# Stages that hand over 128 tokens at a time, in a kernel of two transformer blocks

## The chip, the core and the metric

The kernel runs on one core of a Trainium2 chip. The metric is device time in microseconds (us) for one execution. Three runs of the kernel before took 1229.35, 1230.10 and 1230.11 us, median 1230.1.

## The reference

256 tokens of width 1024, all in float32, go through two blocks, one after the other.

```python
# first block: h = layer_norm(x); then for each of two layers
h = layer_norm(ALPHA * h + mix @ w_o, ln1_g, ln1_b)        # attention and Fourier mixing
h = layer_norm(ALPHA * h + swiglu(h, w_gu, w_down), ln2_g, ln2_b)
# swiglu: (silu(h @ w_gate) * (h @ w_up)) @ w_down, inner width 2816
# second block: mod = silu(c) @ w_ada + b_ada, 9 vectors of 1024 (shift, scale, gate of three sublayers)
u = rmsnorm(h, g) * (1 + scale) + shift
h = h + 0.5 * gate * swiglu_2(u, ...)    # FFN
h = h + gate * mixer(u, ...)             # convolution and stick-breaking attention, merged
h = h + 0.5 * gate * swiglu_2(u, ...)    # FFN
out = rmsnorm(h, final_g)
```

## The kernel before

**Weights.** All weights stream as 184 chunks of 128 x 2048 numbers through three slots. Each chunk is split into two fp32r parts: ScalarE rounds it (`w_hi`, L802), VectorE subtracts (`w_lo`, L1114). The input of a stage is split in the same way (`x_hi`, `x_lo`), and a product is three passes, hi x hi, hi x lo, lo x hi, added in one PSUM bank (`passes`, L410 to L419; L418 is its matmul). SyncE loads the next chunk into a slot when its `w_lo` is ready.

**The order.** Each engine has its own instruction list, written out by hand; semaphores tie them, and an engine never passes a waiting instruction. A semaphore is waited for with its count, so `acc_ready` f+1 means its (f+1)-th increment.

**FFN.** It takes 33 chunks: 11 gate, 11 up, 11 down. On TensorE the order is gate n, up n, down n-1 (`ffn`, `gate_up`, `ffn_down`). Gate and up go to banks 0 and 1, weights stationary and 256 tokens moving, 16 groups of three matmuls in a chunk. Down accumulates into the four banks 4 to 7 (`to_residual`; two banks for each half of the tokens), 24 matmuls of 512 columns. The last down chunk finishes bank after bank. ScalarE takes `silu` of gate, VectorE multiplies by up, both make `hid_hi` and `hid_lo`.

**Modulation.** While the first three FFNs run, VectorE also computes c_act * w_ada for one sublayer, in eight tiles of 384 columns (`ada_tile`, L1227 and L1230), one at the end of each loop step, behind `hidden_lo`, which waits for the down chunk of that step, and a split. The 128 partitions are then summed by TensorE: the 1024 gate columns with a matrix of ones in fp32r (`sum_gates`, L534) before the last down chunk, the 2048 shift and scale columns in fp32 with one moving column each (`sum_shifts`, L542) after it. `keep_gates` and `keep_shifts` add the biases.

**Between two stages.** VectorE adds the four banks to `h` with statistics (`layer_residual`, L1143, L1130) or gates them first (`gated_residual`, L1159, L1163, squares on ScalarE, L820). GpSimd takes the power -0.5 (`inverse_root`, L338). VectorE scales all four quarters to `z` (`layer_scaled`, L1152, or `rms_scaled`, L1178), TensorE transposes them (`transposes`, L493), ScalarE applies gain and shift in eight calls (`input_full`, L810), and VectorE makes `x_hi` and `x_lo` in eight pairs (`input_split`, L1185, L1187). Then the next products begin, tile by tile. Meanwhile GpSimd computes `h = z * gain + shift` for the residual of a LayerNorm stage (`residual_stream`, L353, L358).

## Time and profile before

| | |
|---|---|
| median of three runs | 1230.1 us |
| profiled execution | 1230.18 us |
| its span, first to last instruction | 1228.5 us |
| mean granted TensorE clock | 0.981 |
| TensorE busy | 1174.2 us (96%) |
| VectorE busy | 812.7 us (66%) |
| ScalarE busy | 559.5 us (46%) |
| GpSimd busy | 115.0 us (9%) |

A row of a timeline gives the start in us, the duration, engine and line, the operation, output and inputs with their shapes, how many were merged (x), and in brackets the idle time of the engine before it and who ended it. A matmul's duration holds its way through the array, so the distance of two starts is what one costs. An fp32 matmul leaves two records, an fp32r matmul one. PEclk is the granted clock as a share of the full one.

### The profile page before, as it was taken

Reading aid. Unit: us, or ns where it says so; the run is one execution under the profiler, and the core shown is the slowest. Engines: PE = TensorE matmul, PEld = TensorE weight load, DVE = VectorE, ACT = ScalarE, POOL = GpSimd, SP = SyncE. Lnnn points to the kernel's source line nnn. Section 1 sums busy time; section 2 is a strip of 40 time slices with the busy share of each in tenths; the row PEclk is TensorE's granted clock in tenths of the full one; section 3 lists DMA queues with packets and bytes.
Section 4 is the critical chain, followed back from the end, with each engine's and each line's share of the span. In section 5 each row is a group of like instructions: output and inputs, shape, how many; then the busy total and the mean of one; then the engine's idle time right before and its main releaser. Section 6 shows DMA issues by size and latency. Waiting matters only on the chain.

```text
span 1228.5 us, 20207 instructions
## 1 busy us (share of the span) xinstructions
PE 1174.2 (96%) x8020; PEld 1077.2 (88%) x8020; DVE 812.7 (66%) x1040; ACT 559.5 (46%) x650; POOL 115.0 (9%) x99
## 2 busy tenths in 40 slices
PE   5999999999899999999969999999999998999997
PEld 4887999999787799999969999988989997999996
DVE  6486867777857586777785677766467477444444
ACT  4483543343457354334344434335695435433432
POOL 3300700000330070000010000000000000000000
PEclk8999999999999999999979999998999999999999
DMA  9612477775361257777535666754424543555540
GB/s 365 225 69 103 174 266 296 275 288 206 124 220 70 103 182 266 287 278 293 201 134 213 242 254 265 291 191 161 168 82 149 194 154 149 201 182 176 199 171 35
DMA packets 34852, 242.68 MB, mean 198 GB/s; under 512 B 3793, under 2 KB 5217, under 8 KB 8177
## 3 DMA queue, kind: packets, MB, share of 16 engines
q1 hardware_dynamic: 27792, 196.03, 43.1%
q0 software_dynamic: 5520, 45.17, 10.0%
q10 hardware_dynamic: 1488, 0.76, 0.2%
q8 instruction: 37, 0.61, 0.2%
q14 instruction: 15, 0.11, 0.0%
HBM read 240.90 MB, written 1.05 MB: 197 GB/s over the span
## 4 chain that ended last, share of the span: by engine, by line
PE 79%; DVE 10%; ACT 5%; issue 4%; DMA 1%; SPq 0%; POOL 0%; DVEq 0%; ACTq 0%
PE bank L418 74%; ACT w_hi L802 2%; DVE x_lo L1187 1%; PE bank L493 1%; DVE w_lo L1114 1%; DVE work L1230 1%; PE bank L581 1%; DVE small L1130 1%; DMA raw<-stream 1%; DVE h L1143 1%; DVE x_hi L1185 1%; DVE h L1163 1%; DVE z L1159 1%; PE bank L558 1%; PE bank L571 1%
## 5 line engine op out<-in xcount | busy, mean ns | idle before, releaser
L1114 DVE TENSOR_TENSOR w_lo<-raw,w_hi 128x2048 fp32r<-128x2048 f32 x184 | 431.9, 2354 | 225.8 <-ACT w_hi L802 225.7
L418 PE MATMUL bank<-x_hi,w_hi 128*128 128x256 f32 x1824 | 519.5, 285 | 4.7 <-DVE w_lo L1114 2.3
L418 PE MATMUL bank<-x_lo,w_hi 128*128 128x256 f32 x1824 | 516.1, 283 | 0.0
L418 PE MATMUL bank<-x_hi,w_lo 128*128 128x256 f32 x1824 | 516.0, 283 | 0.0
L802 ACT ACTIVATE w_hi<-raw 128x2048 fp32r<-128x2048 f32 x184 | 350.8, 1908 | 181.3 <-PE bank L418 175.9
L418 PEld LDWEIGHTS bank<-x_hi,w_hi 128*128 128x128 f32 x1824 | 349.7, 192 | 11.2 <-issue 4.8
L418 PEld LDWEIGHTS bank<-x_lo,w_hi 128*128 128x128 f32 x1824 | 349.9, 192 | 1.8
L418 PEld LDWEIGHTS bank<-x_hi,w_lo 128*128 128x128 f32 x1824 | 349.9, 192 | 0.0
L418 PE MATMUL bank<-w_hi,hid_hi 128*128 128x512 f32 x352 | 139.3, 396 | 2.1 <-DVE hid_lo L1218 2.1
L418 PE MATMUL bank<-w_lo,hid_hi 128*128 128x512 f32 x352 | 139.0, 395 | 0.0
L418 PE MATMUL bank<-w_hi,hid_lo 128*128 128x512 f32 x352 | 139.0, 395 | 0.0
L1230 DVE SCALAR_TENSOR_TENSOR work<-work,c_act 128x384 f32 x168 | 103.9, 619 | 5.9
L832 ACT ACTIVATE hid_hi<-work 128x512 fp32r<-128x512 f32 x44 | 27.7, 630 | 151.2 <-PE bank L418 134.8
L1218 DVE TENSOR_TENSOR hid_lo<-work,hid_hi 128x512 fp32r<-128x512 f32 x44 | 32.7, 743 | 81.7 <-ACT hid_hi L832 81.7
L828 ACT ACTIVATE work<-bank 128x512 f32<-128x512 f32 x44 | 26.3, 598 | 126.4 <-PE bank L418 126.4
L418 PEld LDWEIGHTS bank<-w_hi,hid_hi 128*128 128x128 f32 x352 | 66.2, 188 | 17.6 <-DVE hid_lo L1218 3.4
L418 PEld LDWEIGHTS bank<-w_hi,hid_lo 128*128 128x128 f32 x352 | 66.0, 187 | 16.1
L418 PEld LDWEIGHTS bank<-w_lo,hid_hi 128*128 128x128 f32 x352 | 66.0, 187 | 14.1
L338 POOL TENSOR_TENSOR small<-small 128x1 f32<-128x1 f32 x18 | 11.6, 643 | 541.5 <-DVE small L1169 428.1
L418 PE MATMUL bank<-w_hi,x_hi 128*128 128x512 f32 x112 | 46.6, 416 | 7.3 <-DVE x_lo L1187 4.7
L493 PE MATMUL bank<-c,z 128*128 128x128 f32 x112 | 23.9, 400 | 28.7 <-DVE z L1152 17.9
L376 POOL DMA_DIRECT2D work<-ada x21 | 11.1, 528 | 418.2 <-DVE work L1230 401.1
(162 smaller groups left out, 1124.7 us busy)
## 6 DMA issues: line engine op xcount, KB each, us to landing
raw<-stream SPq DMA_DIRECT2D x184, 1024.0 KB, 4.8
...
c<-consts SPq DMA_DIRECT2D x1, 962.0 KB, 13.0
...
```

What stands on the lines that cost most here:

```text
L418: last = nc.tensor.matmul(out, stationary, moving, start=start and i == 0, stop=stop and i == 2, skip_group_check=True)
L493: last = nc.tensor.transpose(XT[k // 2][:, k % 2 * S + m * P:k % 2 * S + (m + 1) * P], z[:, m, k * P:(k + 1) * P], ident)
L558: last = nc.tensor.matmul(SCORES[u][:, m * S:(m + 1) * S], qT[r:r + HD, p, m * P:(m + 1) * P], kT[r:r + HD, p, :], start=True, stop=True, ...
L571: last = nc.tensor.transpose(bank[:, kk * S + m * P:kk * S + (m + 1) * P], probs[:, h % 3, 0, m, kk * P:(kk + 1) * P], ident)
L581: last = nc.tensor.matmul(bank[:, at:at + VD], aT_s[:, h % 2, kk, m * P:(m + 1) * P], v_s[:, kk, h * VD:(h + 1) * VD], start=kk == 0, stop ...
L802: nc.scalar.activation(w_hi[j % SLOTS][:, :], raw[j % SLOTS][:, :], ACT.Copy).then_inc(hi_ready, 1)
L828: nc.scalar.activation(gate_act, B[0][:, :], ACT.Silu).then_inc(silu_done, 1)
L832: nc.scalar.activation(out[:, :, :].rearrange("p k n -> p (k n)"), hidden, ACT.Copy)\
L1114: nc.vector.tensor_tensor(w_lo[j % SLOTS][:, :], raw[j % SLOTS][:, :], w_hi[j % SLOTS][:, :].bitcast(F32), ALU.subtract).then_inc(lo_ready, 1)
L1130: nc.vector.bn_stats(bn[:, b, :], tile_of(h, b)).then_inc(bn_done, 1)
L1218: nc.vector.tensor_tensor(lo[:, :, :].rearrange("p k n -> p (k n)"), hidden, hi[:, :, :].rearrange("p k n -> p (k n)").bitcast(F32), ALU.s ...
L1230: nc.vector.scalar_tensor_tensor(acc, ada_raw[:, k, :], c_act[:, k:k + 1], acc, ALU.mult, ALU.add).then_inc(ada_step, 1)
```

## The change

- **Width of the FFN's products.** `x_hi` and `x_lo` lie side by side in `x_parts`. For each weight tile one matmul multiplies `w_hi` by both (512 columns, a whole bank), one adds `w_lo` x `x_hi` (256 columns) (`split_projection`). Gate has banks 0 and 1, up banks 2 and 3. The two halves of a bank are then added: ScalarE copies one (`gate_rest_out`, `up_rest_out`), VectorE adds the other (`gate_summed`, `after_up`).
- **Handover.** The last two chunks before a norm finish banks 4 and 5 (the first 128 tokens) ahead of 6 and 7. Norm, transposition and split are done for 128 tokens at a time, and the first two chunks of the next stage run over the first 128 tokens, then, after the second half's `transposes`, over the others (`half_projection`, `token_rows`). In a half, a product with `w_lo` has 128 columns.
- **LayerNorm.** VectorE computes `h` itself, `(h - mean) * gain * root + shift`, in two fused operations (`layer_rows`). That is what is transposed; ScalarE only rounds it (`input_high`) and VectorE subtracts (`input_low`). `residual_stream` is gone. Only for the first norm does `first_rows` compute `h` apart, on VectorE. The RMSNorm stages keep gain and shift after the transposition, now as eight calls of 128 columns for each half (`input_full`).
- **Modulation sums.** All are split in two fp32r parts. `sum_shifts` has 32 matmuls with two moving columns and stands in the middle of the last up chunk; its bias is added at once. `sum_gates` stays before the last down chunk. The bias of the gates is added to one partition before the sum, and ScalarE copies the result (`keep_gates`).
- **Start and end.** The first half of `x` and of the first chunk are loaded first. At the end `h * final gain` is computed before the root is known (`final_gain`), then scaled (`final_scaled`).

```diff
+            def split_projection(t, j, pair, ks=range(KT)):
+                pe.wait_ge(lo_ready, 3 * t + (j + 1))
+                wh, wl = chunk(w_hi, j % SLOTS, KT), chunk(w_lo, j % SLOTS, KT)
+                for k in ks:
+                    for n in range(2):
+                        cols = slice(n * P, (n + 1) * P)
+                        nc.tensor.matmul(pair[:, n, :], wh[:, k, cols], x_parts[:, k, :, :].rearrange("p a n -> p (a n)"),
+                                         start=k == 0, stop=False, skip_group_check=True)
+                        last = nc.tensor.matmul(pair[:, n, 0:S], wl[:, k, cols], x_hi[:, k, :], start=False,
+                                                stop=k == KT - 1, skip_group_check=True)
...
+            def half_projection(t, j, pair, n_in, m):
+                if m == 0:
+                    pe.wait_ge(lo_ready, 3 * t + (j + 1))
+                wh, wl = chunk(w_hi, j % SLOTS, KT), chunk(w_lo, j % SLOTS, KT)
+                for k in range(KT):
+                    input_tile(n_in, k, m)
+                    for n in range(2):
+                        cols = slice(n * P, (n + 1) * P)
+                        both = pair[:, n, :].rearrange("p (a n) -> p a n", a=2)[:, :, tokens(m)]
+                        nc.tensor.matmul(both, wh[:, k, cols], x_parts[:, k, :, tokens(m)], start=m == 0 and k == 0,
+                                         stop=False, skip_group_check=True)
+                        last = nc.tensor.matmul(pair[:, n, tokens(m)], wl[:, k, cols], x_hi[:, k, tokens(m)],
+                                                start=False, stop=k == KT - 1, skip_group_check=True)
+                if m == 1:
+                    last.then_inc(chunk_done, 1)
...
+            def token_projection(t, j, n_in):
+                token_rows(t, j, B[0], 0, n_in, 0)
+                token_rows(t, j + 1, B[0], 1, n_in, 0)
+                transposes(n_in, 1)
+                token_rows(t, j, B[1], 0, n_in, 1)
+                token_rows(t, j + 1, B[1], 1, n_in, 1)
...
+            def transposes(n, m):
+                for c in range(2):
+                    b = 2 * m + c
+                    if direct(n):
+                        pe.wait_ge(h_ready, 4 * n + b + 1)
+                    else:
+                        pe.wait_ge(z_ready, 4 * scaled_before(n) + b + 1)
+                    for k in range(4):
+                        last = nc.tensor.transpose(XT[b][:, k * P:(k + 1) * P],
+                                                   (h if direct(n) else z)[:, m, (4 * c + k) * P:(4 * c + k + 1) * P],
+                                                   ident)
+                    last.then_inc(transposed, 1)
...
                 gate_up(t, j + 2, 1)
-                ffn_down(t, j + 4, FT * f, first=True)
+                down(t, j + 4, FT * f, start=True)
                 with pe.Fori(0, FT - 3) as i:
                     gate_up(t + i, j + 5, i + 2)
-                    ffn_down(t + i, j + 7, FT * f + i + 1)
-                gate_up(t + (FT - 3), j + 5, FT - 1)
-                ffn_down(t + (FT - 3), j + 7, FT * f + (FT - 2))
+                    down(t + i, j + 7, FT * f + i + 1)
+                if with_ada:
+                    pe.wait_ge(gate_ready, FT * f + FT - 1)
+                    split_projection(t + (FT - 3), j + 5, GATE)
+                    pe.wait_ge(up_ready, FT * f + FT - 1)
+                    split_projection(t + (FT - 3), j + 6, UP, ks=range(0, 4))
+                    sum_shifts(f)
+                    split_projection(t + (FT - 3), j + 6, UP, ks=range(4, KT))
+                else:
+                    gate_up(t + (FT - 3), j + 5, FT - 1)
+                before_last, last = j + 3 * (FT - 3) + 7, j + 3 * FT - 1
+                pe.wait_ge(hid_ready, FT * f + FT - 1)
+                pe.wait_ge(lo_ready, 3 * t + (before_last + 1))
+                residual_banks(before_last, (0, 1), hid_hi, hid_lo, 0)
                 if with_ada:
                     sum_gates(f)
-                ffn_down(t, j + 3 * FT - 1, FT * f + (FT - 1), last_step=True)
-                if with_ada:
-                    sum_shifts(f)
+                else:
+                    residual_banks(before_last, (2,), hid_hi, hid_lo, 0)
+                pe.wait_ge(hid_ready, FT * f + FT)
+                pe.wait_ge(lo_ready, 3 * t + (last + 1))
+                residual_banks(last, (0,), hid_hi2, hid_lo2, 0, stop=True).then_inc(res_bank, 1)
+                residual_banks(last, (1,), hid_hi2, hid_lo2, 0, stop=True).then_inc(res_bank, 1)
+                residual_banks(before_last, (2, 3) if with_ada else (3,), hid_hi, hid_lo, 0).then_inc(chunk_done, 1)
+                residual_banks(last, (2,), hid_hi2, hid_lo2, 0, stop=True).then_inc(res_bank, 1)
+                if n_out in (2, 6):
+                    transposes(n_out, 0)
+                residual_banks(last, (3,), hid_hi2, hid_lo2, 0, stop=True).then_inc(chunk_done, 1)
+            def sum_shifts(f):
+                pe.wait_ge(ones_ready, 1)
+                pe.wait_ge(acc_ready, 2 * f + 1)
+                pe.wait_ge(gate_ready, FT * f + FT)
+                for q in range(SHIFT_SCALE):
+                    for i in range(2):
+                        at = (i * SHIFT_SCALE + q) * P
+                        last = nc.tensor.matmul(B[0][:, 2 * q:2 * q + 2], mix_flat[:, at:at + P], ones_r[:, 0:2],
+                                                start=q == 0 and i == 0, stop=i == 1, skip_group_check=True)
+                last.then_inc(shifts_reduced, 1)
             def sum_gates(f):
...
+                pe.wait_ge(acc_ready, 2 * f + 2)
+                pe.wait_ge(ada_kept, f + 1)
+                for c in range(2):
+                    for i in range(2):
+                        at = (2 * i + c) * HALF
+                        last = nc.tensor.matmul(B[c][:, :], ones_r[:, :], mix_flat[:, at:at + HALF], start=i == 0,
+                                                stop=i == 1)
                 last.then_inc(gates_reduced, 1)
...
+            def input_high(n, m):
+                for c in range(2):
+                    act.wait_ge(transposed, 4 * back(n) + 2 * m + c + 1)
+                    nc.scalar.activation(quarter(x_hi, m, c), four(XT[2 * m + c][:, :]), ACT.Copy)\
+                        .then_inc(x_hi_ready, 1)
+            def input_full(n, m, gain, shift):
+                for c in range(2):
+                    act.wait_ge(transposed, 4 * back(n) + 2 * m + c + 1)
+                    if m == 1:
+                        act.wait_ge(x_ready, 4 * back(n) + c + 1)
+                    for k in range(4):
+                        cols = slice(k * P, (k + 1) * P)
+                        last = nc.scalar.activation(x_full[:, c, cols], XT[2 * m + c][:, cols], ACT.Identity,
+                                                    bias=shift(4 * c + k), scale=gain(4 * c + k))
+                    last.then_inc(x_full_ready, 1)
...
+                def gate_rest_out(t, j):
                     act.wait_ge(chunk_done, 3 * t + (j + 1))
-                    if not first:
-                        act.wait_ge(hidden_ready, step)
-                    nc.scalar.activation(gate_act, B[0][:, :], ACT.Silu).then_inc(silu_done, 1)
-                def hidden_hi(step, out=hid_hi):
-                    act.wait_ge(hidden_ready, step + 1)
+                    nc.scalar.activation(gate_rest.rearrange("p (a n) -> p a n", a=2), GATE[:, :, S:2 * S], ACT.Copy)\
+                        .then_inc(gate_rest_kept, 1)
+                def silu(n):
+                    act.wait_ge(gate_ready, n + 1)
+                    act.wait_ge(hidden_ready, n)
+                    nc.scalar.activation(gate_act, gate_rest, ACT.Silu).then_inc(silu_done, 1)
+                def up_rest_out(t, j, n):
+                    act.wait_ge(chunk_done, 3 * t + (j + 2))
+                    act.wait_ge(hidden_ready, n)
+                    nc.scalar.activation(up_sum.rearrange("p (a n) -> p a n", a=2), UP[:, :, S:2 * S], ACT.Copy)\
+                        .then_inc(up_rest_kept, 1)
+                def hidden_hi(n, out=hid_hi):
+                    act.wait_ge(hidden_ready, n + 1)
                     nc.scalar.activation(out[:, :, :].rearrange("p k n -> p (k n)"), hidden, ACT.Copy)\
                         .then_inc(hid_hi_ready, 1)
                 def step(t, j, n):
-                    after_gate(t, j, n)
+                    gate_rest_out(t, j)
                     split(t, j + 3)
+                    silu(n)
+                    up_rest_out(t, j, n)
                     split(t, j + 4)
                     act.wait_ge(chunk_done, 3 * t + (j + 3))
                     hidden_hi(n)
                     split(t, j + 5)
...
                 if with_ada:
                     act.wait_ge(ada_step, KT * ADA_STEPS * (f + 1))
-                    nc.scalar.activation(mix_hi[:, 0:4, :].rearrange("p k n -> p (k n)"),
-                                         ada_acc[:, SHIFT_SCALE * P:], ACT.Copy).then_inc(acc_hi_ready, 1)
-                after_gate(t, j + 5, FT * f + (FT - 1))
+                    nc.scalar.activation(mix_flat[:, 0:SHIFT_SCALE * P], ada_acc[:, 0:SHIFT_SCALE * P], ACT.Copy)\
+                        .then_inc(acc_hi_ready, 1)
+                gate_rest_out(t, j + 5)
                 split(t, j + 8)
-                hidden_hi(FT * f + (FT - 1), hid_hi2)
+                silu(FT * f + (FT - 1))
+                if with_ada:
+                    act.wait_ge(acc_shifted, f + 1)
+                    act.wait_ge(shifts_reduced, f + 1)
+                    nc.scalar.activation(mix_flat[:, 0:KT * P], ada_acc[:, SHIFT_SCALE * P:], ACT.Copy)\
+                        .then_inc(acc_hi_ready, 1)
+                up_rest_out(t, j + 5, FT * f + (FT - 1))
                 if not final:
                     split(t, j + 9)
-            def layer_columns(l, gain, shift):
-                return lambda k: lp[l][:, gain + k:gain + k + 1], lambda k: lp[l][:, shift + k:shift + k + 1]
+                hidden_hi(FT * f + (FT - 1), hid_hi2)
+                if with_ada:
+                    keep_gates(f)
...
+            def layer_rows(n, m):
+                dve.wait_ge(gain_rows_landed, 32 * n + 32)
+                for b in (2 * m, 2 * m + 1):
+                    nc.vector.scalar_tensor_tensor(tile_of(z, b), tile_of(h, b), moments[:, m, 0:1],
+                                                   gain_rows[:, 0, b % 2 * HALF:(b % 2 + 1) * HALF], ALU.subtract,
+                                                   ALU.mult).then_inc(y_ready, 1)
+                dve.wait_ge(inv_root_ready, half_of(n, m) + 1)
+                for b in (2 * m, 2 * m + 1):
+                    dve.wait_ge(y_ready, 4 * (n - 1) + b + 1)
+                    nc.vector.scalar_tensor_tensor(tile_of(h, b), tile_of(z, b), inv_root[:, m:m + 1],
+                                                   gain_rows[:, 1, b % 2 * HALF:(b % 2 + 1) * HALF], ALU.mult,
+                                                   ALU.add).then_inc(h_ready, 1)
...
+                def gate_summed(n):
+                    dve.wait_ge(gate_rest_kept, n + 1)
+                    rest = gate_rest.rearrange("p (a n) -> p a n", a=2)
+                    nc.vector.tensor_tensor(rest, GATE[:, :, 0:S], rest, ALU.add).then_inc(gate_ready, 1)
+                def after_up(n, first=False):
+                    dve.wait_ge(up_rest_kept, n + 1)
+                    rest = up_sum.rearrange("p (a n) -> p a n", a=2)
+                    nc.vector.tensor_tensor(rest, UP[:, :, 0:S], rest, ALU.add).then_inc(up_ready, 1)
+                    dve.wait_ge(up_ready, n + 1)
                     dve.wait_ge(silu_done, n + 1)
                     if not first:
                         dve.wait_ge(hid_ready, n)
-                    nc.vector.tensor_tensor(hidden, gate_act, B[1][:, :], ALU.mult).then_inc(hidden_ready, 1)
+                    nc.vector.tensor_tensor(hidden, gate_act, up_sum, ALU.mult).then_inc(hidden_ready, 1)
...
                 def step(t, j, n, i):
+                    gate_summed(n)
                     split(t, j + 3)
-                    after_up(t, j, n)
+                    after_up(n)
                     split(t, j + 4)
                     dve.wait_ge(chunk_done, 3 * t + (j + 3))
                     hidden_lo(n)
...
                     if with_ada:
                         ada_tile(i)
...
+                gate_summed(FT * f + (FT - 1))
                 split(t, j + 8)
                 if with_ada:
-                    dve.wait_ge(acc_hi_ready, f + 1)
-                    nc.vector.tensor_tensor(mix_lo[:, 0:4, :].rearrange("p k n -> p (k n)"),
-                                            ada_acc[:, SHIFT_SCALE * P:],
-                                            mix_hi[:, 0:4, :].rearrange("p k n -> p (k n)").bitcast(F32),
-                                            ALU.subtract).then_inc(acc_ready, 1)
-                after_up(t, j + 5, FT * f + (FT - 1))
+                    dve.wait_ge(acc_hi_ready, 2 * f + 1)
+                    nc.vector.tensor_tensor(mix_flat[:, SHIFT_SCALE * P:2 * SHIFT_SCALE * P],
+                                            ada_acc[:, 0:SHIFT_SCALE * P],
+                                            mix_flat[:, 0:SHIFT_SCALE * P].bitcast(F32), ALU.subtract)\
+                        .then_inc(acc_ready, 1)
+                    dve.wait_ge(gate_rows_landed, 48)
+                    row = ada_acc[0:1, SHIFT_SCALE * P:]
+                    nc.vector.tensor_tensor(row, row, gate_rows[0:1, f, :], ALU.add).then_inc(acc_shifted, 1)
+                    keep_shifts(f)
+                    dve.wait_ge(acc_hi_ready, 2 * f + 2)
+                    nc.vector.tensor_tensor(mix_flat[:, KT * P:2 * KT * P], ada_acc[:, SHIFT_SCALE * P:],
+                                            mix_flat[:, 0:KT * P].bitcast(F32), ALU.subtract).then_inc(acc_ready, 1)
+                after_up(FT * f + (FT - 1))
                 hidden_lo(FT * f + (FT - 1), hid_hi2, hid_lo2)
                 if not final:
                     split(t, j + 9)
-                if with_ada:
-                    keep_gates(f)
...
+                n, chunks = 2 * l + 1, LAYER_CHUNKS * l + O0 + 4
+                layer_residual(n, 0, chunks)
+                layer_residual(n, 1, chunks)
+                layer_rows(n, 0)
+                layer_residual(n, 2, chunks)
+                input_low(n, 0)
                 split(t, 13)
+                layer_residual(n, 3, chunks)
+                layer_rows(n, 1)
+                input_low(n, 1)
                 split(t, 14)
                 ffn(t, G0, l, True)
-                layer_residual(2 * l + 2, LAYER_CHUNKS * (l + 1))
```

## Rows read from the trace of the kernel before

**Rows 1.** The page, part 1: busy time, share of the span, instructions by engine.

```profile
PE 1174.2 (96%) x8020; PEld 1077.2 (88%) x8020; DVE 812.7 (66%) x1040; ACT 559.5 (46%) x650; POOL 115.0 (9%) x99
```

**Rows 2.** Timeline, 220 to 228 us, PE: start us, us, engine line op.

```profile
219.92 0.39 PE L418 MATMUL bank<-w_hi,hid_lo 128*128 128x512 f32 x1
222.02 0.40 PE L418 MATMUL bank<-w_hi,hid_lo 128*128 128x512 f32 x1
222.26 0.28 PE L418 MATMUL bank<-x_hi,w_hi 128*128 128x256 f32 x1
227.89 0.28 PE L418 MATMUL bank<-x_hi,w_lo 128*128 128x256 f32 x1
```

**Rows 3.** Timeline, PE, short moving operands: 315 to 319 us, then 72 to 90.

```profile
315.28 3.63 PE L542 MATMUL bank<-c,work 128*128 128x1 f32 x32
...
72.15 0.39 PE L610 MATMUL bank<-work,tables 128*128 128x127 f32 x2
74.47 1.00 PE L581 MATMUL bank<-work 128*128 128x64 f32 x8
```

**Rows 4.** Timeline, last steps of the first FFN, 288 to 310 us.

```profile
290.45 0.40 PE L418 MATMUL bank<-w_hi,hid_lo 128*128 128x512 f32 x1
300.67 1.06 ACT L858 ACTIVATE mix_hi<-work 128x1024 fp32r<-128x1024 f32 x1 [7.27 <-DVE work L1230]
...
304.05 2.29 DVE L1114 TENSOR_TENSOR w_lo<-raw,w_hi 128x2048 fp32r<-128x2048 f32 x1 [3.41 <-ACT w_hi L802]
306.25 1.22 DVE L1259 TENSOR_TENSOR mix_lo<-work,mix_hi 128x1024 fp32r<-128x1024 f32 x1
309.58 0.50 PE L418 MATMUL bank<-w_hi,hid_hi 128*128 128x512 f32 x1 [0.70 <-DVE hid_lo L1218]
```

**Rows 5.** Timeline, output projection to FFN of layer 1, 418 to 438 us.

```profile
419.87 0.69 DVE L1143 SCALAR_TENSOR_TENSOR h<-h,bank 128x512 f32<-128x512 f32 x1 [2.41 <-PE bank L418]
423.44 0.39 PE L418 MATMUL bank<-w_hi,mix_lo 128*128 128x512 f32 x1
426.18 0.87 POOL L338 TENSOR_TENSOR small<-small 128x1 f32<-128x1 f32 x1 [2.52 <-DVE small L1136]
426.61 3.47 PE L493 MATMUL bank<-c,z 128*128 128x128 f32 x16 [2.78 <-DVE z L1152]
429.04 4.00 ACT L810 ACTIVATE x_full<-bank,lp 128x256 f32<-128x256 f32 x8 [8.64 <-PE bank L493]
437.29 0.38 PE L418 MATMUL bank<-x_hi,w_hi 128*128 128x256 f32 x1 [0.77 <-DVE w_lo L1114]
```

**Rows 6.** Chain that ended last, in order of time: start us, us, what.

```profile
17.80 13.84 PE bank L418 x48
331.39 5.74 PE bank L418 x24
597.92 1.91 ACT w_hi L802
645.49 160.00 PE bank L418 x1128
806.13 1.91 ACT w_hi L802
845.37 5.76 PE bank L418 x24
1020.96 0.70 DVE z L1159
1037.79 178.50 PE bank L418 x1254
```

**Rows 7.** Timeline, PE, 119 to 130 us; then windows: busy by engine, PEclk, DMA.

```profile
124.67 0.41 PE L418 MATMUL bank<-x_hi,w_lo 128*128 128x256 f32 x1
124.88 0.41 PE L418 MATMUL bank<-x_hi,w_hi 128*128 128x256 f32 x1
...
630.00:638.00 8.00, 3.25 (x16) 3.16 (x16) 5.84 (x15) 3.32 (x10) 2.26 (x4) 0.50 0.09 20
```

601 lines of the change are left out of this document (347 added, 254 removed).

## The prediction

> **What bounds the kernel now.** First the page's busy shares: TensorE works 96% of the span, VectorE 66%, ScalarE 46% [rows 1]. The timeline of a steady FFN stretch then shows what a matmul costs start to start. Ten starts with 512 moving columns lie 0.233 us apart. From 222.26 to 227.89 lie 48 starts with 256 columns, so 5.63/47 = 0.120 each, without a gap [rows 2]. The third view is the chain in order of time: nearly everything is `bank L418`, TensorE's products, with breaks where one stage hands over to the next [rows 6]. So two things can move the time: the number and pace of the products, and what TensorE waits for at the borders. One execution is worked on: 1228.5 us of span, 1230.18 in all, against a median of 1230.1. The sum is made against 1230.2.
>
> **Part 1: wide products in the FFN.** For each weight tile, three matmuls of 256 columns become one of 512 (w_hi with x_hi and x_lo side by side) and one of 256: 3 x 0.120 = 0.359 becomes 0.233 + 0.120 = 0.353, 0.0066 saved [rows 2]. A chunk has 16 such groups; 18 chunks in each of three FFNs and 20 in the last are outside the borders worked out below: 74 x 16 x 0.0066 = 7.8 us saved. Bounds: nothing, if the pair takes 0.359, and 15 us, if the wide matmul keeps the 0.2267 that 512 columns take elsewhere (0.013 a group). I take 7.8, since 0.233 is the pace in the FFN itself. The parts must now be added up: two ScalarE copies (about 0.5 each) and two VectorE sums (0.69, like the row at 419.87 [rows 5]) per step of three chunks. VectorE had 3 splits (2.2 each), 1.4 of hidden work and 5.0 of modulation per step, 13.0; with 1.4 more it is 14.4 of the step's 16.9. TensorE's work hides it, and the sum is off its path; were the cover gone, it would cost up to 1.4 x 36 steps = 50 us, but the lateness of each sum is no more than a down product (5.6 us) can hold, so I take zero.
>
> **Part 2: the modulation sum moves into the last up product.** Before, `sum_shifts` came after the last down product and `sum_gates` before it. Now TensorE, in order, does half of the last up chunk, then waits for `acc_ready` 2f+1, and behind it stand the rest of up, two down chunks and the handover. What does this wait need? All eight modulation tiles (`ada_step` at its last value), a copy of 2048 columns on ScalarE, then, in ScalarE's order, the gate copy and the split of the next chunk; on VectorE `gate_summed`, the split's low part and only then the subtraction of 2048 columns. Let X be the end of the down product before (290.69, 0.24 after the start at 290.45). Modulation work ended at 300.65, X+9.96, when ScalarE's copy began [rows 4]. Nothing in the change makes it earlier: it stays behind the down-dependent `hidden_lo` and a split. Then: copy of 2048 at the 1.9 of ScalarE's splits (`w_hi` in [rows 6]) less 0.1 of overlap, to X+11.8; gate copy 0.5, X+12.3; split 1.8, X+14.1; low part 2.2 (304.05 to 306.25), X+16.4; subtraction of 2048, again 2.3, X+18.7. TensorE arrives after 16 groups and 8 groups: 24 x 0.353 = 8.5. The wait is 10.2 us, in each of three FFNs.
>
> Then the sum itself, 3.7 [rows 3] as before, up's second half 2.8, two banks of down 2.8, gates 0.93, 0.3 of waiting for `hid_lo`: the last down product starts at X+29.2 where it started at 309.58, X+18.9 [rows 4]. What follows is down's 5.6 plus 2.8 of moved rows, and no sum (3.7): all products end at X+37.6 against X+28.2. That is 9.4 us, three times: 28.2.
>
> A second price is the clock. After long TensorE idling the granted clock was 0.50 (630 to 638), the level of 1.2 GHz; a 256-column product then took 0.21 instead of 0.12 [rows 7]. Ten idle microseconds should bring this. The sum, whose pace is that of its weight loads (36 intervals or so at 0.11 to 0.12 [rows 3]), would go from 3.7 to about 6.6, and the products behind it would lose some 1.8, as they did at that border: 4.7 each, 14.1 in all. Bounds 0 and 6.5 each.
>
> **Part 3: handover by 128 tokens.** The chain of one norm gets shorter, but twice as many matmuls stand in the first two chunks of an FFN. For each group and half: one of 2 x 128 columns (0.120) and one of 128. The trace has no product of this type with 128 columns, so it is bounded. Loads with one moving column lie 0.11 to 0.118 apart, those with 64 columns (1.00 less a tail of 0.28, over seven) 0.103 [rows 3]: a 128x128 weight load costs that much, whatever moves. Above: the unrounded fp32 kind with 127 columns needs two records, 0.22 in all [rows 3]. I take 0.11, so a chunk's half is 16 x 0.23 = 3.7 and two chunks are 14.7, instead of 11.5. That leaves 3.2 us per FFN to be earned back.
> The Trainium skill ("TensorE: Matmul & The Clock Gate", Back-to-back issue gap) gives an isolated gap of N/2.4 + 2.5 ns, 56 ns at 128 columns. By it 256 such matmuls would take 14 us less, about 1257 in all. The loads of this trace speak against that.
>
> The borders, each from the last products before it to the third chunk after it, walked through instruction by instruction in each queue (VectorE 0.67 to 0.70 per 512-column operation, ScalarE 0.5 per call, `pow` 0.9, a split 2.2, 16 transposes 1.8 at full clock and 3.3 at half [rows 5]):
> - Output projection to FFN (twice). Products end at E = 423.68; up starts at 437.29, E+13.6 [rows 5], the third chunk at E+19.2. New: bank 1 is complete at E-4.1. VectorE's residual, statistics, `y` and `h` for it last till E+0.9, TensorE idles from E-1.4, the first half's products run E+3.0 to 10.3, the split between them hidden. The second half's residual comes behind that split on VectorE, its `h` is out at E+10.6, its x_lo at 12.4, the products end at 19.8. +0.6 each.
> - FFN to layer 1: up to X+46.5 before (331.39 plus a chunk [rows 6]). New 54.0, 7.6 more; less the 9.4 booked above, -1.8.
> - FFN to FFN (two norms): 645.49 + 5.75 is X+54.1, with X = 597.1 [rows 6]. New 64.9: each half waits for rows, squares, `pow`, z, eight 128-column calls that take ScalarE about 0.43 each, and a split. 10.8 less 9.4: +1.4.
> - FFN to mixer: X+45.7 (845.37 + 5.6, X = 805.3), new 56.4: +1.35.
> - Mixer to the last FFN (from 1020.96 to 1037.79 + 5.7 before): +3.0.
> - Start. The chunk pair ended at 31.6 (17.80 + 13.84). Half of x lands first, but VectorE now needs the first low half, the second half's statistics and a split between; I get 33.6: +2. Bounds -3 and +4.
> - End: z by one multiply each instead of a fused pair, half of it early: -0.5.
> Sum 2 x 0.6 - 1.8 + 1.4 + 1.35 + 3.0 + 2 - 0.5 = +6.7, bounds -8 and +15. The gain rows on VectorE take the slow POOL stream's place and lie inside these walks.
>
> **Sum.** 1230.2 - 7.8 + 28.2 + 14.1 + 6.7 = 1271.4, say 1271 us. Own range 1258 to 1286.
>
> **Rivals.**
> - The sum is ready in time. Place: the wait inside the last up product. If modulation, copy and subtraction are out by X+8.5 there is no idling and no clock loss: 1230.2 - 7.8 + 6.7 = 1229, and with the dearer saving of part 1 (15) 1222. The point from which it decides: faster than before as soon as wait and clock together cost under (15 - 6.7)/3 = 2.8 us per FFN. For it: only 5 1/3 of the eight tiles are in the columns concerned, so data could be there. Against it: the wait asks for all eight, and the copy started at X+9.98 [rows 4]. Chance 0.09.
> - Products with 128 columns cost 0.22, as unrounded fp32 does: 256 x 0.11 = 28 more, 1299. For it: no row of the rounded kind under 256 columns. Against it: only that the dtype is unchanged. Chance 0.10.
> - The added copies and sums bind: ScalarE's gate copy, which waits for TensorE, now stands ahead of the split, and `silu` behind it waits for VectorE. At 0.5 us lost in each of 36 steps: 1289. Against it: 2.5 us of VectorE left per step. Chance 0.05.
> - TensorE keeps its full clock through the wait: 1257, in the range. Chance 0.08.
> The forecast has 0.68.
>
> **Range and chances.** The bounds of parts 1 and 3 and the clock give 1250 to 1290; reaching toward both outer cases, 1242 to 1296. This kernel's runs tell 0.2% (2.5 us) from nothing. Faster 0.08, same 0.02, slower 0.90.
>
> **What would show it.** A PE gap of about 10 us in the last up chunk of the first three FFNs, released by the 2048-column subtraction, then a PEclk of 0.5; a pair of matmuls 0.353 apart in the steady FFN; 0.23 per group in the first two chunks of an FFN; VectorE still ahead of TensorE in steady steps. No gap there, or x_hi/x_lo pairs much under 0.34, would prove me wrong.

## The result and the profile after

The changed kernel takes 1275.7 us (median of 4, 1274.35 to 1276.27) against 1230.1 for the kernel before on the same chip (1229.35 to 1231.48): 1.0368 times as long, 95% interval 1.035 to 1.0386. The forecast was 1271, with a range of 1242 to 1296. The profiled execution has a span of 1273.9 us at a mean granted clock of 0.967 (before: 1228.5 at 0.981), so 45.4 us are to be found.

The page's busy shares of the changed kernel answer to [rows 1]:

```profile
PE 1194.6 (94%) x6868; PEld 1032.7 (81%) x6868; DVE 866.2 (68%) x1079; ACT 618.7 (49%) x768; POOL 43.2 (3%) x67
```

TensorE executes 1152 matmuls fewer and is yet busy 20 us longer, which a lower clock can do, and its share fell, so it also waits more. Who it waits for is in the waits of its queue (us in total, times, longest):

```profile
PE bank L633 <- DVE mix_parts L1477: 30.3, 3, 10.1
PE bank L447 <- DVE x_parts L1400: 8.9, 4, 3.1
PE bank L496 <- DVE x_parts L1400: 8.3, 4, 2.5
```

L633 is the shift sum in the middle of the last up chunk, L1477 the subtraction of 2048 columns: 10.1 us in each of three FFNs, and only the very first wait for the input (8.1 us once, 10.6 before) comes near it. The timeline of the end of the first FFN, VectorE and ScalarE, shows why that subtraction is late; it answers to [rows 4], with X = 291.72 here (0.24 after the last start of the down product, as in the prediction):

```profile
297.04 4.54 DVE L1444 SCALAR_TENSOR_TENSOR work<-work,c_act 128x384 f32 x7
304.04 0.69 DVE L1417 TENSOR_TENSOR work<-bank,work 128x512 f32<-128x512 f32 x1 [2.46 <-ACT work L968]
305.83 2.29 DVE L1302 TENSOR_TENSOR w_lo<-raw,w_hi 128x2048 fp32r<-128x2048 f32 x1 [1.10 <-ACT w_hi L929]
308.04 2.29 DVE L1477 TENSOR_TENSOR mix_parts<-work,mix_parts 128x2048 fp32r<-128x2048 f32 x1
...
301.61 1.91 ACT L1019 ACTIVATE mix_parts<-work 128x2048 fp32r<-128x2048 f32 x1 [7.27 <-DVE work L1444]
303.43 0.58 ACT L968 ACTIVATE work<-bank 128x512 f32<-128x512 f32 x1
303.90 1.90 ACT L929 ACTIVATE w_hi<-raw 128x2048 fp32r<-128x2048 f32 x1
```

The modulation work ends at 301.58. ScalarE copies, then takes the gate copy and the split of a weight chunk, and VectorE takes the gate sum and the low part of that chunk before it comes to the subtraction: six operations in two queues, one behind the other. TensorE's timeline at the same place, and behind it its windows (us, busy by engine, granted clock, DMA):

```profile
310.43 6.96 PE L633 MATMUL bank<-ones_r,mix_parts 128*128 128x2 f32 x32 [10.10 <-DVE mix_parts L1477]
317.25 0.77 PE L479 MATMUL bank<-x_parts,w_hi 128*128 128x512 f32 x1
...
322.52 0.46 PE L447 MATMUL bank<-w_hi,hid_hi 128*128 128x512 f32 x1
```

```profile
302.00:306.00 4.00, 0.00 (x0) 0.00 (x0) 0.86 (x2) 4.00 (x4) 0.00 (x0) 0.95 0.00 0
306.00:310.00 4.00, 0.00 (x0) 0.00 (x0) 4.00 (x2) 0.32 (x1) 0.00 (x0) 0.50 0.13 27
310.00:318.00 8.00, 7.57 (x34) 7.50 (x35) 1.79 (x4) 0.51 (x1) 0.00 (x0) 0.50 0.28 118
318.00:322.00 4.00, 4.00 (x15) 3.42 (x14) 1.23 (x1) 0.55 (x1) 0.00 (x0) 0.50 0.00 0
322.00:326.00 4.00, 4.00 (x18) 3.26 (x17) 1.61 (x3) 2.92 (x3) 0.00 (x0) 0.92 0.00 0
```

The granted clock falls in the idle time and is at 0.50, the 1.2 GHz level, from 306 to past 322. The sum takes 6.96 us where the kernel before took 3.63 at this place [rows 3]; the eight groups behind it take 5.27 (317.25 to 322.52) where 8 x 0.353 = 2.82 is the pace at full clock. So this place costs 10.1 + 3.3 + 2.45 = 15.9 us. In the second and third FFN the wait (10.1) and the sum (6.96) are the same, but the kernel before took 4.45 for its sum there, and the eight groups take 4.50 and 4.35: 10.1 + 2.5 + 1.7 = 14.3 and 10.1 + 2.5 + 1.5 = 14.1. The three places cost 44.3 us, nearly the whole loss.

Why the sum of the kernel before was longer there, its own trace shows. Timeline of TensorE at the end of the second FFN, then the sum of the third, then windows of the second:

```profile
621.71 4.45 PE L542 MATMUL bank<-c,work 128*128 128x1 f32 x32
634.75 1.54 PE L493 MATMUL bank<-c,z 128*128 128x128 f32 x6 [8.58 <-DVE z L1178]
...
829.91 4.45 PE L542 MATMUL bank<-c,work 128*128 128x1 f32 x32
```

```profile
620.00:624.00 4.00, 4.00 (x31) 3.64 (x29) 3.86 (x8) 0.00 (x0) 0.36 (x1) 1.00 0.72 262
624.00:626.00 2.00, 2.00 (x13) 2.00 (x12) 1.93 (x4) 0.00 (x0) 0.20 (x1) 0.58 0.00 0
```

TensorE is busy ahead of this sum and through it. The 0.58 says that the clock fell at about 624.3, 2.6 us into the sum; the idle time of 8.58 begins only behind it, at 626.17.

Where the rest went, by the starts of down products in four traces (before, changed, and e6 and e7 of the experiments below); each column is the change of that section's length against before:

| section of the span | before, us | forecast | changed | e7 | e6 |
|---|---|---|---|---|---|
| start to first down product of FFN 1 | 148.23 | +2.4 | +2.84 | +2.04 | -0.48 |
| to first down product of FFN 2 (attention of layer 1 between) | 306.43 | +11.0 | +12.83 | -3.90 | -2.07 |
| to that of FFN 3 (FFN to FFN) | 208.21 | +13.6 | +14.00 | -2.19 | -1.77 |
| to that of FFN 4 (mixer between) | 392.29 | +16.5 | +17.69 | +2.90 | -1.57 |
| to the last down product of FFN 4 | 153.96 | -1.9 | -2.05 | -2.04 | -2.03 |
| to the end of the span | 19.38 | -0.5 | +0.09 | +0.09 | -0.08 |
| sum | 1228.5 | +41.1 | +45.4 | -3.1 | -8.0 |

A steady FFN step of three chunks lasts 16.88 us in the changed kernel and 17.11 before: the wide products give what they should. In the first two chunks of an FFN the pairs of the half-width products lie 0.231 apart; both come from the timeline of the first FFN of the changed kernel:

```profile
125.81 0.33 PE L496 MATMUL bank<-x_parts,w_hi 128*128 128x256 f32 x1
125.98 0.22 PE L498 MATMUL bank<-x_parts,w_lo 128*128 128x128 f32 x1
126.04 0.34 PE L496 MATMUL bank<-x_parts,w_hi 128*128 128x256 f32 x1
```

### The profile page after: what moved, and what is told of

The parts are those of the page before. It is cut to its first block, busy times and chain, and to the rows that moved or that the text cites. A ratio compares the mean times of both kernels' runs of the same rounds, so it can differ in the third digit from the quotient of the medians.

```text
span 1273.9 us, 18138 instructions
## 1 busy us (share of the span) xinstructions
PE 1194.6 (94%) x6868; PEld 1032.7 (81%) x6868; DVE 866.2 (68%) x1079; ACT 618.7 (49%) x768; POOL 43.2 (3%) x67
## 4 chain that ended last, share of the span: by engine, by line
PE 80%; DVE 8%; ACT 7%; issue 4%; DMA 1%; POOL 0%; SPq 0%; DVEq 0%; POOLq 0%; ACTq 0%
PE bank L447 35%; PE bank L479 23%; PE bank L481 11%; PE bank L496 4%; ACT w_hi L929 3%; DVE w_lo L1302 2%; PE bank L633 2%; PE bank L498 1%; DVE work L1444 1%; ACT x_full L946 1%; PE bank L683 1%; DVE small L1318 1%; PE bank L673 1%; PE bank L660 1%; DMA raw<-stream 1%
## 5 line engine op out<-in xcount | busy, mean ns | idle before, releaser
L1302 DVE TENSOR_TENSOR w_lo<-raw,w_hi 128x2048 fp32r<-128x2048 f32 x183 | 418.8, 2289 | 150.5 <-ACT w_hi L929 150.3
L479 PE MATMUL bank<-x_parts,w_hi 128*128 128x512 f32 x1280 | 458.8, 402 | 0.0
L481 PE MATMUL bank<-x_parts,w_lo 128*128 128x256 f32 x1280 | 361.6, 283 | 0.0
L479 PEld LDWEIGHTS bank<-x_parts,w_hi 128*128 128x128 f32 x1280 | 243.2, 190 | 59.9
L481 PEld LDWEIGHTS bank<-x_parts,w_lo 128*128 128x128 f32 x1280 | 244.4, 191 | 1.4
L447 PE MATMUL bank<-x_parts,w_hi 128*128 128x256 f32 x832 | 153.0, 286 | 0.7 <-ACT work L1213 0.7
L447 PEld LDWEIGHTS bank<-x_parts,w_hi 128*128 128x128 f32 x832 | 129.4, 191 | 3.8 <-issue 2.0
L447 PE MATMUL bank<-x_parts,w_lo 128*128 128x256 f32 x416 | 117.6, 283 | 0.0
L447 PE MATMUL bank<-w_hi,x_parts 128*128 128x512 f32 x224 | 77.2, 418 | 11.7 <-DVE x_parts L1400 8.9
L447 PEld LDWEIGHTS bank<-x_parts,w_lo 128*128 128x128 f32 x416 | 79.6, 191 | 0.0
L447 PEld LDWEIGHTS bank<-w_lo,hid_hi 128*128 128x128 f32 x352 | 66.1, 188 | 14.1
L496 PE MATMUL bank<-x_parts,w_hi 128*128 128x256 f32 x256 | 65.8, 356 | 10.3 <-DVE x_parts L1400 8.3
```

Source lines behind the costliest of these rows:

```text
L447: last = nc.tensor.matmul(out, stationary, moving, start=start and i == 0, stop=stop and i == 2, skip_group_check=True)
L479: nc.tensor.matmul(pair[:, n, :], wh[:, k, cols], x_parts[:, k, :, :].rearrange("p a n -> p (a n)"), start=k == 0, stop=False, skip_group_ ...
L481: last = nc.tensor.matmul(pair[:, n, 0:S], wl[:, k, cols], x_hi[:, k, :], start=False, stop=k == KT - 1, skip_group_check=True)
L496: nc.tensor.matmul(both, wh[:, k, cols], x_parts[:, k, :, tokens(m)], start=m == 0 and k == 0, stop=False, skip_group_check=True)
L1302: nc.vector.tensor_tensor(w_lo[j % SLOTS][:, :], raw[j % SLOTS][:, :], w_hi[j % SLOTS][:, :].bitcast(F32), ALU.subtract).then_inc(lo_ready, 1)
```

## Experiments

My theory: the two-part shift sum in the middle of the last up chunk costs nearly everything, first by the queues that its operands go through, then by the clock. Rivals: its place alone costs, in whatever form; the wide products or the added copies are not what they seem; the half-token handover costs more than it gives.

**e1: the subtraction ahead of the gate sum and the split on VectorE.**

```
+                if with_ada:
+                    dve.wait_ge(acc_hi_ready, 2 * f + 1)
+                    (the 2048-column subtraction)
                 gate_summed(FT * f + (FT - 1))
                 split(t, j + 8)
-                if with_ada:
-                    dve.wait_ge(acc_hi_ready, 2 * f + 1)
-                    (the 2048-column subtraction)
```

> The changed kernel, with one thing reordered on VectorE in the last step of the first three FFNs: the 2048-column subtraction that the shift sum waits for stands ahead of the gate sum and of the split of the next chunk. My theory (the 10.1 us stall is VectorE's and ScalarE's queue, not the modulation work): ScalarE's copy still ends at about 303.4, the subtraction takes 2.2, the gate sum 0.7, so the wait ends near 306.3 instead of 310.3, some 3.9 us less, three times: 1264 us (1261 to 1267). The slow sum and the half clock after it stay. Rival 1, the wait is the modulation tiles themselves or ScalarE's copy: no change, 1275. Rival 2, the split moved behind makes the next w_lo late: 1270 to 1275, with a new wait on a split.

Measured: 1262.7 us (1260.54 to 1265.84), ratio to before 1.027 (1.0247 to 1.0292). VectorE of its first FFN, then TensorE:

```profile
301.65 2.29 DVE L1475 TENSOR_TENSOR mix_parts<-work,mix_parts 128x2048 fp32r<-128x2048 f32 x1 [1.98 <-ACT mix_parts L1019]
...
304.69 6.96 PE L633 MATMUL bank<-ones_r,mix_parts 128*128 128x2 f32 x32 [6.25 <-DVE work L1417]
```

The wait is 6.25 instead of 10.10 in all three FFNs, 3.85 three times is 11.6, and 13.0 were measured (12.0 between the two profiled executions). The queue is shown to be 3.9 of the 10.1. The sum takes 6.96 here too.

**e2: the shift sum in plain fp32 from `ada_acc`, at the changed kernel's place.**

```
-                pe.wait_ge(acc_ready, 2 * f + 1)
+                pe.wait_ge(ada_step, KT * ADA_STEPS * (f + 1))
                 pe.wait_ge(gate_ready, FT * f + FT)
                 for q in range(SHIFT_SCALE):
-                    for i in range(2):
-                        (mix_flat part i) x ones_r[:, 0:2]
+                    last = nc.tensor.matmul(B[0][:, 2 * q:2 * q + 1], ada_acc[:, q * P:(q + 1) * P], ones[:, 0:1], ...)
```

> The changed kernel with the shift sum taken in plain fp32 straight from ada_acc, as the kernel before does, but at the new place in the middle of the last up chunk; ScalarE copies and VectorE subtracts only the 1024 gate columns. It waits for the last modulation tile and for the gate sum. My theory (the two-part form costs the wait, the place alone does not): TensorE comes at X+8.5, the last tile is there at about X+10 and the gate sum at X+10.6, so 2 us of wait instead of 10.1; sum 3.6 instead of 6.96; no half clock in the eight groups behind it (2.45 less): 13.9 a time, 41 in all, 1234 us (1230 to 1239). Rival 1, the wait is short but the clock still falls: 1234 + 3 x (3.3 + 2.45) = 1251. Rival 2, the place itself costs, since what the wait needs stays behind a split: 1255 or more. Rival 3, the gate copies and sums in the tail are late next: a new wait ahead of the gate sum, 1240 to 1245.

Measured: 1246.0 us (1241.63 to 1247.26), ratio 1.0122 (1.0099 to 1.0144), 12 us above my figure. TensorE's timeline and windows in its first FFN:

```profile
301.75 4.07 PE L631 MATMUL bank<-c,work 128*128 128x1 f32 x32 [1.99 <-DVE work L1410]
305.69 0.77 PE L479 MATMUL bank<-x_parts,w_hi 128*128 128x512 f32 x1
```

```profile
302.00:306.00 4.00, 4.00 (x32) 4.00 (x33) 3.06 (x3) 1.31 (x2) 0.00 (x0) 0.87 0.21 41
306.00:310.00 4.00, 4.00 (x13) 3.42 (x13) 1.34 (x3) 0.02 (x1) 0.00 (x0) 0.50 0.53 221
310.00:314.00 4.00, 4.00 (x16) 3.22 (x16) 1.38 (x2) 2.81 (x3) 0.00 (x0) 0.78 0.00 0
```

The wait is the 2.0 us that I had written down, but the clock still falls, near the end of the sum, and stays at half for the products behind it. The sums of the second and third FFN, behind the same 2.0 us of wait, took 6.78 and 5.89, since the clock fell sooner in them. That is rival 1. Ten idle microseconds are not needed for the half clock. Is it the wait of 2.0 or the piece of one-column matmuls? e5, e7 and e10 ask that.

**e5: that sum moved behind two banks of the next-to-last down chunk.**

```
-                    split_projection(t + (FT - 3), j + 6, UP, ks=range(0, 4))
-                    sum_shifts(f)
-                    split_projection(t + (FT - 3), j + 6, UP, ks=range(4, KT))
+                    split_projection(t + (FT - 3), j + 6, UP)
...
                 residual_banks(before_last, (0, 1), hid_hi, hid_lo, 0)
                 if with_ada:
+                    sum_shifts(f)        # into bank 2, waits for up_ready too
                     sum_gates(f)
```

> The fp32 shift sum of e2, moved on: behind the first two banks of the next-to-last down chunk, 5.6 us after its place in e2, when its last tile is long there, so that TensorE does not idle ahead of it; the 16 one-column sums still stand in one piece. It asks what halves the clock, since in e2 it fell behind a wait of 2.0 us and a sum of 4.07. My theory now (the piece of one-column matmuls does it, not the wait ahead): no wait, the sum 3.7 to 4.0, and the clock at half behind it for some 5 us of products, 2.4 lost: against e2's 1246 only the 2.0 us wait goes, three times: 1240 us (1237 to 1242). Rival (idling is what lowers the clock): sum 3.6 and full clock behind it, 1246 - 3 x (2.0 + 0.4 + 2.9) = 1230.

Measured: 1248.0 us (1244.45 to 1249.72), ratio 1.0153 (1.0136 to 1.017): a miss, and a badly made experiment. The bank that I had chosen was the up product's, so the sum waited for VectorE's up sum:

```profile
306.78 6.29 PE L631 MATMUL bank<-c,work 128*128 128x1 f32 x32 [2.64 <-DVE work L1414]
```

It had a wait and the piece together again, and separates nothing; it only shows the price once more, with sums of 6.29, 4.88 and 5.80 in the three FFNs.

**e7: no wait, and the 16 sums dealt out among twelve 512-column products.**

```
+                    q = 0
+                    for b in (0, 1):
+                        for i in range(2):
+                            for p in range(3):
+                                residual_pass(before_last, b, i, hid_hi, hid_lo, p)
+                                for _ in range(2 if p == 0 else 1):
+                                    last_sum = sum_shift(q)       # fp32, into bank 0
+                                    q += 1
```

> As e5, but the 16 shift sums are dealt out singly among the twelve 512-column products of the first two banks of the next-to-last down chunk, one or two behind each. My theory (only a piece of small operands halves the clock; between wide products it stays full, and part of their two weight loads each of about 0.115 lies under the 0.233 of a wide product): no wait, no half clock, 2 to 3.7 us for the sums: 1246 - 3 x (2.0 + 2.9 + 0.4 to 2.0) = 1226 to 1230, I take 1229. Rival 1 (the small ones lower the clock wherever they stand): 1240 as e5. Rival 2 (switching between the two kinds costs at each change): 1235 or more.

Measured: 1227.7 us (10 runs, 1226.81 to 1229.38), ratio 0.9987 (0.9977 to 0.9996): 48 us less than the changed kernel, with its wide products and its handover kept. Timeline and window:

```profile
302.42 0.50 PE L643 MATMUL bank<-c,work 128*128 128x1 f32 x4
302.78 0.48 PE L551 MATMUL bank<-w_lo,hid_hi 128*128 128x512 f32 x1
303.10 0.28 PE L643 MATMUL bank<-c,work 128*128 128x1 f32 x2
303.24 0.48 PE L551 MATMUL bank<-w_hi,hid_lo 128*128 128x512 f32 x1
```

```profile
302.00:309.00 7.00, 7.00 (x49) 6.37 (x48) 5.21 (x5) 3.98 (x5) 0.00 (x0) 1.00 0.43 150
```

The twelve products and 16 sums take 302.19 to 308.45, 6.26 us; the products alone are 2.80, so the sums cost 3.46, about what they cost in one piece. My idea that part of their loads hides was wrong; what is gained is the wait and the clock, which stays at 1.00. For the three places that is 3 x (10.1 + 6.96 - 3.46) = 40.8 and 2.45 + 1.7 + 1.5 = 5.7 of products at half clock, 46.5 together, against 48.1 measured (on two chips, on which the kernel before takes 1230.1 and 1229.8). The sections of the table that hold the three places are 16.7, 16.2 and 14.8 shorter than in the changed kernel.

**e10: e7 with the sums in one piece, still without a wait.**

```
-                    q = 0
-                    for b in (0, 1): ...        # dealt out
+                    residual_banks(before_last, (0, 1), hid_hi, hid_lo, 0)
+                    for q in range(SHIFT_SCALE):
+                        last_sum = sum_shift(q)
```

> e7 with the 16 shift sums in one piece again, behind the twelve products of the first two banks of the next-to-last down chunk instead of dealt out among them; same bank, same semaphores, and unlike e5 (whose sum waited 2.64 us for the up product's sum) no wait ahead of it. It settles what halved the clock in e2 and e5, where an idle time of 2.0 to 2.6 us and the piece of one-column matmuls stood together. Theory A (the piece alone does it): the sum 3.7 to 4.5 and the products behind it at half clock for some 5 us, e7's 1227.7 plus 3 x (2.4 + 0 to 1) = 1235 to 1239. Theory B (it takes idle time and the piece together, as in the kernel before, where the clock stayed at 1.00 through the 3.63 us sum and fell only in the idle time behind it): the sum 3.6 at full clock, the products behind it too, 1226 to 1229. I hold B the likelier, since in e2 and e5 the clock fell 3.7 and 1.1 us into the sum, sooner behind the longer idle time.

Measured: 1232.0 us (10 runs, 1230.12 to 1234.5), ratio 1.0021 (1.0011 to 1.003), 4.3 us above e7. Timeline and windows:

```profile
304.61 3.69 PE L638 MATMUL bank<-c,work 128*128 128x1 f32 x32
308.16 2.06 PE L648 MATMUL bank<-mix_parts,ones_r 128*128 128x512 f32 x4
310.01 0.63 PE L447 MATMUL bank<-w_hi,hid_hi 128*128 128x512 f32 x1
```

```profile
304.00:308.00 4.00, 4.00 (x36) 3.86 (x34) 2.83 (x4) 3.34 (x3) 0.00 (x0) 1.00 0.79 262
308.00:311.00 3.00, 3.00 (x10) 2.43 (x10) 2.24 (x2) 1.38 (x3) 0.00 (x0) 0.51 0.00 0
```

TensorE is busy without a break ahead of the sum, in it and behind it, and yet the clock is at half from 308 to 311. Theory B, which I had held likelier, falls; A is right in kind and was too dear: 4.3 us over three places are 1.4 each, not 2.4. What had spoken for B, that the clock of the kernel before stayed at 1.00 through its sum, holds for its first FFN alone: in the other two it fell inside the sum, as shown above, and TensorE had not idled there either. So the clock falls behind the piece of one-column matmuls without any wait. With a wait ahead it stays low for longer (e2, 2.0 us of wait: from about 305 to 311.7), and in e5 (2.64 us) the sum itself ran mostly at half.

**e3: the wide product undone on TensorE alone.**

```
-                        nc.tensor.matmul(pair[:, n, :], wh[:, k, cols], x_parts[:, k, :, :] (512 columns), ...)
+                        nc.tensor.matmul(pair[:, n, 0:S], wh[:, k, cols], x_hi[:, k, :], ...)
+                        nc.tensor.matmul(pair[:, n, S:2 * S], wh[:, k, cols], x_lo[:, k, :], ...)
```

> The changed kernel with the wide product undone on TensorE alone: each product of 512 columns is two of 256, into the same banks, and the copies and sums behind stay. It acts in 80 chunks of 16 groups. My theory (a group takes 0.359 in three and 0.353 in two): 80 x 16 x 0.0066 = 8.4 us more, 1284 us (1282 to 1286). Rival 1, the pair's gain is only in the modelled ends of the records: 1276. Rival 2, VectorE's and ScalarE's added work sets the step in the changed kernel: the slower products hide in it, 1276 to 1279.

Measured: 1280.9 us (1280.31 to 1282.73), 5.1 above the changed kernel, not 8.4. By the starts of its down products its steady step is 17.107, 0.227 longer, which over 40 pairs of chunks is 9.1; 1.5 of it are given back before the first down product (149.54 against 151.07), and its three waits for the sum are 0.2 shorter each. The pace is as I had it; in the total it is mixed with differences of a microsecond or two upstream and in the attention, where the edit does not act. Since the step follows TensorE's matmuls to 0.01 us, VectorE's and ScalarE's added work is hidden: rival 2 falls.

**e6: the wide products alone, on the kernel before.**

```
-                    projection(t, j, B[0], x_hi, x_lo)
+                    split_projection(t, j, GATE)            # banks 0, 1; UP is banks 2, 3
...
+                    nc.scalar.activation(gate_rest, GATE[:, :, S:2 * S], ACT.Copy)
+                    nc.vector.tensor_tensor(gate_rest, GATE[:, :, 0:S], gate_rest, ALU.add)     # and so for up
...
-                for c, bank in ((0, B[3]), (1, B[0])):
+                for c, bank in ((0, B[0]), (1, B[1])):      # gate sum
```

> The kernel before with part 1 of the change alone: wide products in all 22 gate and up chunks of each FFN, the ScalarE copies and VectorE sums that join the two parts; the norms, handovers and modulation sums are those of the kernel before (the gate sum now uses banks 0 and 1). My theory: 88 x 16 x 0.0066 = 9.3 us less on TensorE, given back in part by the longer way from an FFN's last products to its hidden tile (a copy and a sum, at most 1 us four times, mostly hidden by the down product between): 1222 us (1220 to 1226), faster than both kernels. Rival 1, the added PSUM reads slow the handovers: 1228 to 1232. Rival 2, VectorE at 14.4 of 16.9 us in a step misses deadlines: 1235 to 1245.

Measured: 1222.1 us (1221.79 to 1222.32), ratio 0.9938 (0.9922 to 0.9955). As forecast, and faster than both kernels. What it gives back is the wait for the last hidden tile, which answers to the last of [rows 4]:

```profile
307.95 0.50 PE L429 MATMUL bank<-w_hi,hid_hi 128*128 128x512 f32 x1 [1.58 <-DVE hid_lo L1276]
```

1.58 instead of 0.70, three times: 2.6 us of the 9.3. The profiled spans differ by 8.0 and not by the 6.7 that are then left; the other 1.3 was not followed up.

**e8: e7 with the FFNs' first two chunks at full width.**

```
-                half_projection(t, j, GATE, n_in, 0)
-                half_projection(t, j + 1, UP, n_in, 0)
                 transposes(n_in, 1)
-                half_projection(t, j, GATE, n_in, 1)
-                half_projection(t, j + 1, UP, n_in, 1)
+                input_tile(n_in, KT - 1, 1)
+                split_projection(t, j, GATE)
+                split_projection(t, j + 1, UP)
```

> e7 with the half-token handover of the FFNs' first two chunks undone: both halves are transposed and converted, then the two chunks run at full width (11.3 us) instead of in halves (14.7). It asks what the halves are worth. From e2's trace: the second half's rows of h are there at 129.4, its tiles at about 132, and the full-width chunks would end at 143.2 instead of 139.3 (3.9 later); at the FFN-to-FFN border 661.6 instead of 658.6 (3.0 later). My theory: 14 us more over four FFNs, and up to 2.5 each for a half clock behind the longer idle time: e7 plus 18 (14 to 24), so 1247. Rival (the doubled weight loads of the halves cost as much as they hide): e7 within 4 us.

Measured: 1253.7 us (1250.07 to 1254.38), ratio 1.0188 (1.0168 to 1.0208): 26 us above e7, and 8 above my 18. In the changed order of VectorE's work, where the second half's norm comes after the first half's rows and a split, TensorE now idles:

```profile
129.17 1.97 PE L573 MATMUL bank<-c,h 128*128 128x128 f32 x8 [6.41 <-DVE h L1348]
132.54 0.80 PE L479 MATMUL bank<-x_parts,w_hi 128*128 128x512 f32 x1 [1.41 <-DVE x_parts L1395]
```

```profile
132.00:138.00 6.00, 5.46 (x17) 4.68 (x18) 2.69 (x2) 0.00 (x0) 0.00 (x0) 0.50 0.99 364
```

Behind the idle time the first full-width chunk runs at half clock, up to 138. Waiting for both halves costs 26 us in this order of work, but not to the kernel before, whose four banks go through the norm together: e6 has no halves and is still 5.6 us faster than e7.

**e9: e7 with the half products' w_hi matmul at 128 columns instead of 2 x 128.** It leaves out x_lo's term in them (but for the first weight tile).

```
-                        nc.tensor.matmul(both, wh[:, k, cols], x_parts[:, k, :, tokens(m)], ...)
+                        nc.tensor.matmul(pair[:, n, tokens(m)], wh[:, k, cols], x_hi[:, k, tokens(m)], ...)
```

> e7 with the low part of the input left out of the half-width products of each FFN's first two chunks (but for the first weight tile): the w_hi matmul moves 128 columns instead of 2 x 128, so its output lacks that term. It asks what sets the pace of 0.231 a pair there. My theory (each 128x128 weight load takes 0.115, whatever moves): the pair stays at 0.23, the time at e7's within 1 us. Rival (the columns set it, 0.171 for 256 and 0.06 for 128 as the starts of the records read): 0.12 to 0.17 a pair, 56 pairs x 0.06 to 0.11 less in each FFN, 13 to 25 us less in all.

Measured, one run: 1242.7 us, 15 above e7 with a third of the columns gone. Both expectations missed. The pace was as my theory had it, in FFN 1:

```profile
126.74 0.27 PE L500 MATMUL bank<-x_parts,w_hi 128*128 128x128 f32 x1
126.85 0.27 PE L502 MATMUL bank<-x_parts,w_lo 128*128 128x128 f32 x1
126.96 0.28 PE L500 MATMUL bank<-x_parts,w_hi 128*128 128x128 f32 x1
```

0.11 per matmul, 0.223 a pair against 0.231 with half as many columns again: the loads set it. But in FFN 3 the windows of e7 (first) and e9 (second) part:

```profile
626.00:630.00 4.00, 3.19 (x15) 3.22 (x16) 3.73 (x7) 0.87 (x3) 0.00 (x0) 0.50 0.00 0
630.00:634.00 4.00, 4.00 (x27) 4.00 (x27) 3.34 (x5) 3.19 (x5) 0.89 (x2) 0.69 0.04 6
634.00:638.00 4.00, 3.88 (x34) 3.64 (x33) 0.58 (x2) 0.52 (x2) 0.83 (x2) 1.00 0.87 314
```

```profile
626.00:630.00 4.00, 3.78 (x18) 3.81 (x19) 3.73 (x7) 0.79 (x2) 0.00 (x0) 0.50 0.00 0
634.00:638.00 4.00, 4.00 (x22) 4.00 (x20) 0.00 (x0) 0.00 (x0) 0.25 (x1) 0.50 0.95 347
650.00:658.00 8.00, 8.00 (x37) 7.91 (x38) 2.98 (x2) 3.20 (x4) 0.00 (x0) 0.50 0.33 114
658.00:662.00 4.00, 4.00 (x19) 3.50 (x18) 3.24 (x3) 2.62 (x3) 0.00 (x0) 0.70 0.48 201
```

Both come out of the border's wait at half clock. e7, with 256 and 128 columns in turn, is back at 1.00 by 634. e9, with 128 and 128, stays at 0.50 until behind the start of the full-width chunks (657.47). It does not idle more than e7 in these chunks: two waits of 2.08 and 1.93, where e7 has 2.50 and 2.35. Its first down product of FFN 3 is 11.2 us later than e7's, that of FFN 4 another 4.5.

## Why the prediction was right, and where it was not

The sign, the place and the size of the wait were right, and the total within 5 us. The cause given for the lower clock was one of two, and was read from a border where it was the other.

- **Part 1, wide products: 7.8 us saved.** Right. The step is 0.227 shorter, 0.0071 a group where 0.0066 was taken; e6, where they stand alone, is 8.0 us faster between the profiled spans. The sums on the other engines are hidden, but for the wait for the last hidden tile (1.58 instead of 0.70 in e6), which was put at nothing.
- **Part 2, the wait: 10.2 us, three times.** Right: 10.1, and the chain of queues that the prediction walks is the one in the rows. e1 takes two operations out of that chain and the wait falls by 3.85.
- **The last down product at X+29.2.** Measured 326.52, X+34.8. The 5.6 between are the clock, for which 4.7 was booked: the sum was taken at 6.6 (6.96), the products behind it at 1.8 lost (2.45). In the other two FFNs these products lost 1.7 and 1.5, and the sum that the change replaces had taken 4.45 and not 3.7. So wait and clock, forecast at 14.9 a place, cost 15.9, 14.3 and 14.1: 44.3 against 44.7 in all.
- **"Ten idle microseconds should bring this."** In the changed kernel the clock did fall in the idle time, ahead of the sum, and in e1, with 6.25 us of it, too. But the border that the prediction took this from shows another cause: there the clock fell at about 624.3, 2.6 us into the one-column sum, and the idle time began at 626.17. Idle time is not needed: e10 has none and the clock falls too, behind 3.7 us of one-column matmuls. That the booked 4.7 came out near has some luck in it. The kernel before had the same piece, and it cost little there, 0.8 us in two FFNs of three, because the sum was TensorE's last work before a wait (1.8, 8.6 and 0.2 us) and the transposes, and much of the half clock fell on these. So the prediction's rival "the sum is ready in time: 1229" rested on no clock loss, and in one piece there is some: 1232 (e10). It takes the dealt-out form (e7) to get 1227.7.
- **Part 3, the half products: 0.23 a pair.** Right, and by the reason given: a load costs 0.11, whatever moves (e9). The two records of a pair start 0.17 and 0.06 apart, though, not 0.12 and 0.11, so their starts alone would mislead. The Trainium skill's figure for an isolated gap ("TensorE: Matmul & The Clock Gate", Back-to-back issue gap), 56 ns at 128 columns, is not the pace of such products here: e9's rows have 0.11.
- **The borders: +6.7.** Against the table's forecast column the four sections with a stall or a border differ by +0.4, +1.8, +0.4 and +1.2. Of the last three the places of Part 2 explain +1.0, -0.6 and -0.8 (15.9, 14.3 and 14.1 against 14.9), so the borders themselves came 0.8, 1.0 and 2.0 dearer than walked through. The end gave nothing where 0.5 was forecast. The output projection's border in layer 1 went as walked through: its last product starts at 441.71, and without the 2.3 us of idling and transposes among them its products would end at 439.7; the third chunk starts at 458.98, 19.3 later (forecast 19.8). The first section's extra lies in the attention of layer 1: from the last down product's last start to the output projection's last start the changed kernel takes 105.6 us, with a stretch at half clock from 404.6 to 411.4, and e1 and e2, the same there but without such a stretch, take 104.3. What sets that stretch off stays open. So do the extras of the other two borders, and the start: kernels that are alike up to there differ by as much before their first down product (149.2 in e1, 149.5 in e3, 150.5 in e2, 151.1 in the changed kernel).
